# Matrices and states in memory in slot order, the first tile squared from PSUM, the last output in two column pieces

### What does this kernel compute?

```python
for i in range(DEPTH):                       # 4
    h = rmsnorm(x, norm_mix[i])
    if i % 2 == 0: y, c = pool_mixer(h, pool_ctx[j], pos, pool_w[j], pool_scale[j])
    else:          y, S = gla_mixer(h, gla_S[j], gla_w_in[j], gla_w_a2[j], gla_b_a[j], gla_norm[j], gla_w_o[j])
    x = x + y
    x = x + swiglu(rmsnorm(x, norm_ffn[i]), ffn_w1[i], ffn_w3[i], ffn_w2[i])   # 1024 -> 2816 -> 1024
return rmsnorm(x, norm_final), ...
def rmsnorm(x, g):
    return x * lax.rsqrt(jnp.mean(x * x, axis=-1, keepdims=True) + EPS) * g
```

### What does the change do?

1. On the host, each weight matrix is laid out so that the part that fills a slot is one run for each partition (`_tiled`); the GLA states of the samples too. Each load then has a run of up to 2048 f32 elements a partition.
2. The FFN weights, the scan masks and the first pooling weights are no longer issued at once but behind waits on input rows.
3. For rows 0 to 511 ScalarE squares the turned rows from PSUM, VectorE copies them to `xT`, and TensorE sums the squares for each 128 rows.
4. ScalarE runs one small Ln at the start.
5. The last FFN output of tile 3 is made in two pieces of 256 columns; the final norm follows on each.
6. `ORDER` is written anew.

```diff
+FINAL = [(t, STS[t][0], STS[t][1], t) for t in HALVES[0] + HALVES[1][:-1]] + [(3, 1536, 256, 3), (3, 1792, 256, "late")]
+def y_columns(st):
+    t0, n = STS[st.t]
+    return (t0, 0, n) if st.q == 0 else (t0 + (st.q - 1) * n // 2, (st.q - 1) * n // 2, n // 2)
...
+                         ([("y", m, t) for m in range(NCH)] if t != 3 else
+                          [(y, m, t) for y in ("y1", "y2") for m in range(NCH)])]
...
+    def first_norm():
+        key = ("nO", 0)
+        out = []
+        for k in range(4):
+            out += turns(k) + [Step("sx", s="O", n=k, takes=[(key, ("lnO", 1))] if k == 0 else [])]
+        return out + [Step("rx", s="O", gives=[key])]
...
-    steps = [x for k in range(4) for x in turns(k)] + p0[:6] + [x for k in range(4, 8) for x in turns(k)] + p1[:6]
+    steps = first_norm() + [x for k in range(4, 8) for x in turns(k)] + p1[:6]
     for c in range(NCH):
-        steps += p0[6 + c:7 + c] + turns(8 + c)
-    yield from steps + [Step("pump")] + p0[14:] + turns(16) + p1[6:] + p2
+        steps += ([Step("pump")] if c == 2 else []) + p0[6 + c:7 + c] + turns(8 + c)
+    yield from steps + p0[14:] + turns(16) + p1[6:] + p2
...
-    early = 6 if t == 3 else 0
+    early = 2 * nt if t == 3 else 0
...
-    sg_in = din("sg_in", [2, NSS, 4, 128, 256])
+    sg_in = din("sg_in", [2, 4, 128, NSS, 256])
-    w1 = din("ffn_w1", [4, D, DFF])
+    w1 = din("ffn_w1", [4, DFF // 256, 128, 2048])
-    w2 = din("ffn_w2", [4, DFF, D])
+    w2 = din("ffn_w2", [4, 4, 128, DFF // 128 * 256])
...
@@ TensorE
+            def first_sums(st):
...
+                for c in range(NCH):
+                    pe.wait_ge(S["xs"], 2 * st.n + c // 4 + 1)
+                    ins = pe.matmul(open_norm["O"][:, sl], onesb[:, :], hT[:, c, sl], start=(c == 0), stop=(c == NCH - 1))
...
@@ ScalarE
+            act.wait_ge(S["init"], 2)
+            act.activation(rstd[0][:, 0:1], onesb[:, 0:1], AF.Ln).then_inc(S["warm"], 1)
...
+                if st.n < 4:
+                    for half in range(2):
+                        act.wait_ge(S["xt"], 2 * st.n + half + 1)
+                        act.activation(hT[:, half * 4:half * 4 + 4, st.n * 128:(st.n + 1) * 128],
+                                       psum[st.banks[half]][:, :].rearrange("p (c n) -> p c n", c=4), AF.Square,
+                                       scale=1.0 / 32.0).then_inc(S["xs"], 1)
...
@@ VectorE
+            def xturn(st):
+                for half in range(2 if st.n < 4 else 0):
+                    dve.wait_ge(S["xs"], 2 * st.n + half + 1)
+                    dve.tensor_copy(xT[:, half * 4:half * 4 + 4, st.n * 128:(st.n + 1) * 128],
+                                    psum[st.banks[half]][:, :].rearrange("p (c n) -> p c n", c=4)).then_inc(S["xd"], 1)
...
@@ GpSimd
-            pool.dma_start(smk[:, :], scanm_d).then_inc(S["c_smk"], 16)
...
-                    w = w1 if what == "w1" else w3
-                    c = c0 + 2 * i
-                    src = w[l].rearrange("(k p) n -> p k n", p=128)[:, :, c * 128:(c + 2) * 128]
+                    src = (w1 if what == "w1" else w3)[l, (c0 + 2 * i) // 2]
...
             def pump(st):
+                pool.wait_ge(S["x_in2"], 32)
                 for k in range(10):
                     load_f(k)
+                pool.dma_start(smk[:, :], scanm_d).then_inc(S["c_smk"], 16)
...
-            load_g(0)
+            def xturn(st):
+                if st.n == 3:
+                    pool.wait_ge(S["x_in3"], 16)
+                    load_g(0)
```

More of the change, by code:

```diff
@@ L54 @@
[L54 to L68, removed]
@@ L84 @@
-B O F4 O F6 B O F O F2 O F12 O F3 O F7 O2 F O F5 O F11 O F7 O2 F3 O F O F3 O F O F2 O F7 O F O3 F5 O
-F O F7 O F3 O F O F7 O F O F8 O F2 O5 F4 O F10 O F O F O3 F2 O F2 O F O F8 O F2 O8 F O F O4 F4 O F2
-O24
-"""
+O69 F3 O4 F O F5 O2 F2 O F O5 F O F2 O2 F O4 F O3 F O4 F4 O3 F O3 F O3 F O3 F O3 F O3 F O3 F O9 F O3
+F O2 F O F2 O2 F2 O F24 O F6 O3 F2 O2 F5 O F2 O F3 O F4 O F2 O F5 O F O F5 O2 F8 O F2 O F O F3 O F3
+O F2 O2 F14 O F O F4 O F O F O F2 O F5 O F O N F5 O F3 O F2 O F3 O F O F O2 F O2 F4 O F4 O F2 O F O
@@ new lines @@
+F2 O F O F6 O2 F5 N2 F O F3 N3 F O F2 N2 F2 N F3 N2 F3 P2 N2 F2 P2 F N2 P F4 N P F N2 P F P N F2 P F
+N F B F N P2 F N F N2 F4 P2 F N3 P F3 N B F P2 F B F B F P2 F P B F B2 F P B P F B F P4 F5 B F P2 B
+F B F2 P F3 B F B2 F P F P4 B F P B2 F P F2 S P S P B S P B P S B S P4 B F2 P F B P3 F B2 P F B S2 F
+P S P S B2 F P2 F B2 F S B P2 F P4 B F2 B P F B F B F B F4 P F B P2 B P B2 P F P F P2 B P F B P2 F S
+P B S2 F2 P B2 F P2 F B P F2 B S P F P B P F P F P F P F B2 S F3 P B2 F P3 S B S2 B F P F2 S P S F2
@@ new lines @@
+P3 B F B F B F B P3 F P B F2 B F3 B2 P2 F P3 B3 F B F P4 S P S2 F2 B P B2 S F P2 F2 P2 F S P F B2 P
+F3 P2 F B3 F P2 B F2 B F2 B P B S2 B3 S F B3 P2 B S2 F2 B N P2 F3 B3 F2 P F P2 F2 N F2 B F P3 B2 F P
+F3 B2 N2 P3 N B F B4 F B F B N P F P F2 B N B3 P F B F4 B F B N F B N S2 F2 N B F B S2 B F B5 N F P
+N B N S F P B P2 F P B P N B F2 N F2 P N F5 N F3 P2 F3 N S2 F5 P F2 S F2 B F3 P F P2 S P F3 P F B P
+B F P F2 B F P3 F3 P B F P F2 B P2 B P F B P B F B P B P6 S F B F B F2 P2 B F P2 B F2 B P B F B P5 F
@@ new lines @@
+P2 F B F P2 B F2 P B F2 B F B P B F5 B P5 F P2 B F3 P B F P2 B3 P B F B F5 P2 F B F P2 B P F B2 F P2
+F5 P F P2 B P B P B F P2 F3 P3 F2 B3 F P2 F6 P2 B F2 B F P B F N F P B F P B P B2 P F B P F B F B F
+P B2 P B F5 B3 F B F9 B F B F4 B3 F2 B2 F B2 O F2 B F3 B F14 B F B F9 O F2 O F2 O F2 O2 F2 B F O F O
+F2 O F4 O F4 O2 F6 O F O F2 O2 F2 O F O F3 O3 F3 O3 F3 O F O2 F O F2 O2 F3 O F O F4 O2 F5 O F O F2 O
+F O F6 O3 F2 O F2 O F2 O3 F2 O2 F O2 F3 O2 F O F2 O2 F O F2 O F2 O F O F O F4 O2 F O2 F O F O F2 O F
@@ new lines @@
+O F O2 F2 O F3 O F O2 F O F O2 F7 O3 F O F6 O F O F2 O F7 O F O F O2 F5 O F O5 F3 O F2 O F O F O3 F2
+O2 F3 O2 F O F O F2 O2 F4 O F O F2 O F O F2 O2 F O2 F2 O F O F O F2 O F2 O2 F2 O2 F2 O F3 O F4 O F2
+O F4 O F23 O2 F4 O F15 O F3 O F34 O F4 O F O F11 O F O F4 O F11 O F5 O F5 O F5 O F10 O F3 O F6 O F5
+O F N O N2 F3 N F N F2 N F O N F2 N F5 N3 F2 N P F N F N P2 F2 P N2 P N F4 P F3 P2 N P F2 N F N F N3
+F2 P F2 B P N F2 N P N P2 F P F4 B N P B P B P F P B P3 F P F B P F B F2 B2 F B F P F2 P2 B2 F P2 F2
@@ new lines @@
+P F2 P B F P B2 F3 P2 F B2 P F B P F2 P S2 P S F B S P B2 P4 F P S F B P F3 B P F P B2 F S2 B P F P
+S F B F2 S P B S P5 F B4 F B P3 F2 B P F2 B F B F P4 F P B P B2 F B2 F P B F P3 F3 P F S2 F B S P S
+P B2 F P5 F P2 F2 P2 B2 F B3 F P B F S F B S P S F B P2 B S2 B2 P F S P B P F P2 F2 P F P F2 B F P2
+B F2 B F2 B P2 F P2 B P B P F2 P2 B F B2 F S F S F P F B S P2 B S B F P2 B F P B F P B F P F P B P F
+P F B P F B2 F2 S P F S F S P B S F B2 S B2 F B2 P B2 P F P2 S F P2 F B F B N F B F P N F B F4 B F
@@ new lines @@
+P2 N2 P B N F2 P B F P F N B F P2 N B2 N B2 F B F3 B N2 B N B P F2 P F B P2 N F B N P B3 F4 B P F B
+F B P2 B3 N B F B2 F S2 N F S2 B P F B2 F P F B F N B S B F8 N F P F N S F2 P S F2 B F P F2 S F S F2
+P F2 P F P2 F5 B P2 B F B P F3 P B P2 F P F4 B F4 B P F P F2 P F2 B P B F P2 F B F2 B P F P F P B P
+B2 S P B F2 P4 F2 P F2 B P B2 P2 F2 P F B P2 B F P2 B F P3 F B F B F P B2 F P2 F P B F P3 B2 F P3 F
+B P B P F2 P B2 F2 P3 F2 B F P2 B P F P2 B F B P F B F B F B P F P F2 B2 P3 B P2 F B P2 F2 P F2 B P2
@@ new lines @@
+B P F5 B F P2 B P F B3 F B2 P F4 P F B2 F3 B F P F2 B F6 B F3 B2 F7 B F B F3 B3 F2 B2 F B2 F8 B F3 B
+F2 O F5 B2 O F5 O F8 B F3 O F4 O F5 O F3 O F O F5 O2 F4 O F O F3 O F5 O F3 O F2 O3 F O F4 O3 F5 O2
+F7 O F3 O F6 O F O F5 O F2 O F6 O F4 O F5 O F4 O F2 O F8 O2 F7 O2 F3 O2 F2 O F O F4 O F7 O F8 O F2 O
+F3 O F4 O2 F4 O2 F2 O2 F5 O F2 O F O F O F5 O2 F2 O2 F O4 F2 O6 F O F O F O2 F O F2 O6 F O3 F4 O15
+"""
+def y_columns(st):
+    t0, n = STS[st.t]
+    return (t0, 0, n) if st.q == 0 else (t0 + (st.q - 1) * n // 2, (st.q - 1) * n // 2, n // 2)
@@ L127, in __init__ @@
         self.y_uses = {tg: sum(b % 6 == tg % 6 for b in rows[:i]) for i, tg in enumerate(rows)}
-        self.fo_until = [0, 0, 8, 18, 16]
+        self.fo_until = [0, 0] + [sum(n // 64 for _, _, n, _ in FINAL[:i + 1]) for i in range(len(FINAL) - 2)]
     def plan_units(self, units):
@@ L166, in ffn_stream @@
             if p == 8 and final:
-                order = [o for t in tiles for o in [("ab", pr, t) for pr in range(g // 2)] + [("y", m, t) for m in range(NCH)]]
+                order = [o for t in tiles for o in [("ab", pr, t) for pr in range(g // 2)] +
+                         ([("y", m, t) for m in range(NCH)] if t != 3 else
+                          [(y, m, t) for y in ("y1", "y2") for m in range(NCH)])]
             elif p == 1 and bi == 0:
@@ L192, in ffn_stream @@
                         load = K.load_of[p, bi, "wide", 0]
-                        frees = [K.load_of[p, bi, "wide", x] for x in range(g // 2)] if last and i == NCH - 1 else None
+                        frees = ([K.load_of[p, bi, "wide", x] for x in range(g // 2)]
+                                 if last and i == NCH - 1 and what == "y2" else None)
                     else:
```

(139 more changed lines are left out.)

55 lines of the change are left out of this document (17 added, 38 removed), and 2 rows, old and new, of the table SEMAPHORES.

### Where does the old version spend its time?

The page is one execution under the profiler, slowest core; times in us unless marked ns, Lnnn a source line. Parts: engine busy times, 40 slices in busy tenths (PEclk is TensorE's granted clock), DMA queues, the critical chain, the costliest instruction groups (busy, mean ns, idle before and its releaser), DMA issues.

```text
span 2656.3 us, 39306 instructions; the slowest of 8 cores (2642.4 to 2656.3 us)
## 1 busy us (share of the span) xinstructions
PE 2614.5 (98%) x15706; PEld 1367.7 (51%) x15706; DVE 1489.2 (56%) x2576; ACT 1110.2 (42%) x1777; POOL 375.6 (14%) x483
## 2 busy tenths in 40 slices
PE   6999999999999999999999999999999999999998
PEld 3555545555455555444445555555554555555445
DVE  5866555554775455675375435555567555544334
ACT  5422354655565544222232125464556465331213
POOL 1121112111111111111111101211211111001110
PEclk8999999999999999999999999999999999999999
DMA  8495647878766566656537544778865854436663
GB/s 197 54 116 64 82 53 103 131 121 130 114 96 91 70 72 92 79 72 80 67 53 88 71 57 69 88 134 123 127 104 80 133 66 65 55 49 92 92 99 100
DMA packets 409744, 241.08 MB, mean 91 GB/s; under 512 B 44990, under 2 KB 398782, under 8 KB 409532
## 3 DMA queue, kind: packets, MB, share of 16 engines
q0 software_dynamic: 366064, 181.79, 55.9%
q1 hardware_dynamic: 43212, 56.56, 6.8%
q10 hardware_dynamic: 288, 0.23, 0.0%
HBM read 392.39 MB, written 28.83 MB: 159 GB/s over the span
## 4 chain that ended last, share of the span: by engine, by line
PE 95%; DVE 2%; DMA 2%; ACT 1%; issue 0%; SPq 0%; POOL 0%; DVEq 0%; POOLq 0%; ACTq 0%
PE ps L528 94%; DMA fslot<-ffn_w 1%; PE ps L532 1%; DVE hT L548 1%; DMA hT<-xin 1%; DVE arena L552 1%; DVE arena L548 0%; DVE xT L548 0%; ACT arena L536 0%; ACT hT L536 0%; DVE hT L540 0%; ACT L536 0%; ACT rstd L536 0%; DVE gb L540 0%; DVE arena L540 0%
## 5 line engine op out<-in xcount | busy, mean ns | idle before, releaser
L528 PE MATMUL ps<-hT,fslot 128*128 128x512 bf16 (+1 forms) x7040 | 1343.3, 348 | 4.2 <-DMA fslot<-ffn_w 3.8
L528 PEld LDWEIGHTS ps<-hT,fslot 128*128 128x128 bf16 x7040 | 629.5, 98 | 653.5 <-DVE hT L548 4.7
L528 PE MATMUL ps<-gb,fslot 128*128 128x512 bf16 (+1 forms) x3376 | 651.9, 349 | 4.8 <-DMA fslot<-ffn_w 4.8
L540 DVE TENSOR_TENSOR xT<-ps,xT 128x512 f32<-128x512 f32 (+1 forms) x816 | 464.2, 607 | 235.9 <-PE ps L528 233.9
L540 DVE TENSOR_TENSOR gb<-fth,ps 128x512 bf16<-128x512 f32 (+1 forms) x440 | 264.4, 606 | 559.1 <-PE ps L528 505.6
L536 ACT ACTIVATE fth<-ps 128x512 f32<-128x512 f32 (+1 forms) x440 | 233.0, 532 | 788.3 <-PE ps L528 752.6
L569 POOL DMA_DIRECT2D fslot<-ffn_w x270 | 234.8, 871 | 1671.9 <-PE ps L528 1603.5
L528 PEld LDWEIGHTS ps<-gb,fslot 128*128 128x128 bf16 x3376 | 303.9, 98 | 317.5 <-DMA fslot<-ffn_w 5.1
L536 ACT ACTIVATE arena<-arena 128x512 f32<-128x512 f32 (+4 forms) x445 | 217.9, 514 | 242.1 <-DVE arena L548 115.8
L528 PE MATMUL ps<-hT,gslot 128*128 128x512 bf16 (+1 forms) x1440 | 289.9, 347 | 1.7 <-DVE xT L548 0.9
L536 ACT ACTIVATE arena<-ps 128x512 bf16<-128x512 f32 (+5 forms) x343 | 171.9, 528 | 254.0 <-PE ps L528 230.1
(11 more groups left out here) (64 smaller groups left out, 1142.6 us busy)
## 6 DMA issues: line engine op xcount, KB each, us to landing
fslot<-ffn_w POOLq DMA_DIRECT2D x234, 512.0 KB, 7.8
gslot<-gla_w_in POOLq DMA_DIRECT2D x32, 512.0 KB, 8.6
arena<-sg_in SPq DMA_DIRECT2D x64, 256.0 KB, 3.5
ngs<-arena SPq DMA_DIRECT2D x64, 256.0 KB, 3.9
fslot<-ffn_w POOLq DMA_DIRECT2D x36, 384.0 KB, 5.9
y<-arena SPq DMA_DIRECT2D x17, 512.0 KB, 2.7
gslot<-gla_w_in POOLq DMA_DIRECT2D x32, 256.0 KB, 5.8
gslot<-gla_w_o POOLq DMA_DIRECT2D x16, 512.0 KB, 8.9
```

What stands on the lines that cost most here:

```text
L528: return self._fused(self.e.matmul(out, lhsT, rhs, start=start, stop=stop))
L540: return self._fused(self.e.tensor_tensor(out, in0, in1, op))
```

### How fast was the old version?

| | before |
|---|---|
| timed runs, us | 2666.85, 2671.13, 2899.14 |
| median, us | 2671.13 |
| profiled execution's own time, us | 2658.01 |
| span of its slowest core, us | 2656.3 |
| mean granted TensorE clock of the cores | 0.994 to 0.996 |
| bytes of the DMA queues | 241.08 MB in 409744 packets |
| GpSimd's DMA queue | 366064 packets, 181.79 MB, 55.9% of 16 engines' span |

### What was expected?

The prediction took TensorE to bound the kernel nearly everywhere, leaving about 42 us of idle time. Start 9, weights 6 and end 2.5 summed to some 17.5 us off 2667 and 2671 us, giving 2651 us, range 2637 to 2664.

### Did it help?

The kernel needs nearly the same time, 0.3% less.

The changed kernel took 2664.61 us against 2674.69 us (medians of twelve executions each; ratio 0.997, 95% interval 0.9957 to 0.9984). By the ratio that is 8 us less, with an interval of 4.3 to 11.5 us; the two medians lie 10 us apart. The forecast was 17.5 us less, and 2651 us with a range up to 2664. Some executions of every kernel have one die at a much lower clock; the ratios leave them out, and the others are called undisturbed.

The account below looks back on a forecast made before the run.

Parts of the forecast that it names:

- The start: Kernel start up to the first pooling tile: earlier input landing and a shorter first norm, about 9 us less in all.
- the shorter first norm: At the start: squaring straight from PSUM per 128 rows hides a copy, nearly all squares and most sums, 4 us.
- The sentence on the weights: At the start: weights no longer share the DMA engines with the input rows, which land earlier, 5 us.
- The strongest way to the other side: At the first FFN matmul: held-back FFN weights come late, TensorE waits some 25 us longer, 2678 us; no separate chance given.
- The weights' term: TensorE's FFN weight waits, 8.6 us in total: runs of 8 KB a partition instead of 1 KB save 6 us.
- The end: After TensorE's last matmul, read as ending at 2647.92: half the rows finish earlier, 2 to 3 us less.
- The absolute time: Whole kernel: 2651 us, 0.7% less, set from earlier timed runs of 2667 and 2671 us.

### Why was the prediction wrong?

The main cause of the measured gain is the memory layout. With the layout alone the kernel took 2654.86 us against 2659.81 beside it, 5 us less, where the whole change gained 8 us in its own comparison and 3 in a second one. It acts on the slower core of each pair, whose TensorE waits for FFN weights fell from 6.1 to 8.4 us down to 1.6 to 2.2. The direction of the forecast was right. Of its 17.5 us (0.7%) 8 came (0.3%), and the time of 2664.61 us lay above the range.

The start was the step that failed. The prediction gave it 9 us: 5 for input rows that land earlier because "the weights no longer share the DMA engines with the input rows", 4 for the shorter first norm. Up to the first norm both came. It was ready 8.1 us earlier on core 4 (17.9 instead of 26.0 us): 3.8 us of that because the fourth input block landed at 12.4 instead of 16.2, and 4.3 by the shorter way behind it. But the first FFN matmul came only 2.1 us earlier in the mean (57.3 instead of 59.4), and 0.4 us in a second trace. The sum took the gain at the norm for a gain at the first FFN matmul. The sentence on the weights was in part a misreading of the diff, made in the text on the change too. It holds for the first pooling weights and the scan masks, which were issued at 2.2 and 1.6 us and now go out at 13.0 and 30.8 (core 4). The FFN weights had not been issued at once: in the order of the steps they stood behind the whole first pooling tile, and they were posted from 48.0 us on, when the last input block had landed at 42.0 (core 4). The change posts all ten between 25.5 and 30.2 us, just before and beside the last two input blocks (29.2 and 30.1). Those then take 14.3 and 18.8 us to land, where they took 3.5 and 4.7, and TensorE, in its fixed order, waits to turn them before it can go on to the FFN. With the ten loads and the scan masks behind the input, and nothing else altered, these blocks landed in 5.8 and 6.1 us, the first FFN matmul came at 51.5 us in the mean and the kernel took 2645.5 and 2646.9 us in two executions. That is 13 us below the kernel before beside it, and 9 to 11 below the changed kernel's 2656.22. So some 8 us at the start, nearly the 9 of the prediction, were there to be had, and the change itself gave them back by moving the FFN weight loads forward.

The Trainium skill says in DMA: Bandwidth & Descriptors, section Queues, rings and completion order, that a DMA engine takes turns between the queues that have work for it. The trace agrees as far as it can: input loads of SyncE's queue took 14.3 and 18.8 us to land while GpSimd's queue held ten weight loads, and 5.8 and 6.1 us with no weight load beside them.

The strongest way to the other side was that weights held back would come too late for the first FFN matmul, read as 64.99 us, and cost 25 us, for 2678 us in all (2651 and 25 make 2676). That matmul was at 60.6 us on the core read (64.99 is a later piece of the chain), and the loads were not held back but moved 22.5 us forward. The real risk lay the other way round. Even with all ten loads behind the input, the waits for FFN weights were 3.6 us at most on any core.

The weights' term, 6 us, was right within its noise: waits of up to 8.6 us fell to at most 2.5 (3.6 in the second trace), and the layout alone moved the time by 5 us.

The end, 2.5 us, was sized from the wrong matmul. The chain's last TensorE piece, which ends at 2647.92 us, is the sum of squares, and turns to rows still follow it, up to 2649.4. From the last matmul the end came 6.9 us later before and 5.7 to 5.8 us after, so 1.2 us are put down to the two column pieces; no run made that edit alone.

The three measured terms, 2.1, 5 and 1.2, make 8.3 us, and the change's own comparison showed 8. In the second comparison, where the start gave 0.4, it showed 3 us with an interval that includes no gain. The start explains 1.7 us of that difference. Perhaps 1 us more is clock: while its waits at the start are longer, TensorE stands at 1.2 GHz for longer, and in the first 150 us it is busy at that level for 16.0 us in the mean of the cores, where the unchanged kernel's second trace has 14.0; half of the 2 us would be lost (an estimate from the granted clock in the traces). The rest is within the intervals and stays open.

The absolute time was forecast from 2667 and 2671 us for the kernel before; that kernel's median was then 2674.69 over twelve executions, and 2659.8 and 2659.7 in the later comparisons. The changed kernel's trace carries an estimated 13 to 20 us of lower clock on die 0, and in eleven of the twelve executions of its first comparison die 0 is at 0.986 to 0.993 and die 1 at 0.993 to 0.997 (in the twelfth die 0 is at 0.87). In the second comparison eight of its ten executions, and eleven of thirteen of the kernel before, have both dies at 0.993 to 0.997, and the changed kernel took 2656.22 us. So the clock lifted the changed kernel's time in the first comparison, and with it the 2664.61 us. For the timed executions of the kernel before in that comparison the clock was not recorded, so it is not shown that both were slowed alike, and the 8 us are less sure than their interval says.

### What carries over to other kernels?

Long runs for each partition save little busy time where TensorE is the bound. They pay on the core of a pair that waits for weights, and they let GpSimd post loads fast, which is itself a danger. When a load becomes cheap to issue, look at what is already in flight and is needed first, and put the load behind the landing of that. A term taken from shortening one link of a start chain is worth its size only if the next link does not wait for something else: follow the chain on to the first matmul that matters, and ask of every moved DMA where it was posted before, in us, and not only where the diff puts it.

### What did the runs show of the hardware?

- TensorE's granted clock on one die can drop to 0.81 for some 4 to 8 us at a time while the engine is busy on both sides of it, the two cores of a pair together: 18 stretches on cores 2 and 3, 13 on cores 0 and 1, none on the other die. In another trace, of a variant with eight of the ten weight loads put behind the input, cores 6 and 7 had three such stretches of 152 us in all, one of them 146 us long, and ended at 2664.1 and 2669.4 us, beside 2639.3 to 2648.4 on the cores without. The Trainium skill tells in TensorE: Matmul & The Clock Gate, Part 1, of a peak-current limit that takes a die to 13/16 of the clock when three of its cores run dense matmuls, and holds it while the load lasts. The level is the one seen here; the holding is not: eight busy cores ran at 1.00 for nearly all of these traces, and the measurement decides.
- Two cores of a pair running the same program with equal data sizes do not end together: in one execution of the kernel before one core of each pair ended at 2643.5 to 2645.4 us, the other at 2652.0 to 2655.0, and which of the two it is changes from one execution to the next. The slower one is the one with the weight waits.
- Posting loads with short runs holds up the issuing engine: from the first to the last of ten weight loads GpSimd needed 26 to 30 us with runs of 1 KB (first trace of the kernel before, all cores) and 4.7 us with runs of up to 8 KB (the same kernel with the new layout alone, all cores). Beside input loads still under way it was 45 us (core 3 of the changed kernel with its layout undone) against 4.7 us (core 4 of the changed kernel). One issue itself is only 0.87 against 0.53 us; what fills the time between the issues is not shown.
